# w_down in a hybrid decoder layer: one quarter loaded in pass 2, one ahead of the last residual sum, down products in the order of the loads

**Profiler page.** The page is one execution under the profiler, slowest core; times in us unless marked ns, Lnnn a source line. Parts: engine busy times, 40 slices in busy tenths (PEclk is TensorE's granted clock), DMA queues, the critical chain, the costliest instruction groups (busy, mean ns, idle before and its releaser), DMA issues.

```text
span 1148.0 us, 25737 instructions; the slowest of 8 cores (1131.3 to 1148.0 us)
## 1 busy us (share of the span) xinstructions
PE 1021.1 (89%) x9316; PEld 632.7 (55%) x9316; DVE 540.7 (47%) x1032; ACT 402.8 (35%) x880; POOL 263.5 (23%) x267
## 2 busy tenths in 40 slices
PE   0449689898999879999889898999999999999997
PEld 0326376675776668776667643444444444444464
DVE  4524666476568467876366422133223322332332
ACT  1214467666556414444234443003300330132011
POOL 1723343354334224443233310000000000000000
PEclk9979899999999989999999999899999999999999
DMA  9989568973286567554998899231033203310131
GB/s 175 171 149 196 97 136 173 179 172 91 76 164 141 135 130 150 161 167 148 203 226 237 203 214 191 68 115 57 1 110 110 56 18 112 110 38 28 55 93 56
DMA packets 120091, 146.70 MB, mean 128 GB/s; under 512 B 53512, under 2 KB 74632, under 8 KB 119968
## 3 DMA queue, kind: packets, MB, share of 16 engines
q1 hardware_dynamic: 86432, 89.08, 26.8%
q0 software_dynamic: 26624, 45.62, 25.3%
q10 hardware_dynamic: 6912, 10.36, 2.6%
HBM read 148.43 MB, written 42.21 MB: 166 GB/s over the span
## 4 chain that ended last, share of the span: by engine, by line
PE 70%; DVE 9%; issue 6%; POOL 6%; DMA 4%; ACT 2%; another core or an unknown queue 2%; SPq 1%; DVEq 1%; POOLq 0%; ACTq 0%
PE PS L1169 21%; PE PS L1146 19%; PE PS L1034 5%; PE PS L992 3%; POOL arena L2126 3%; PE PS L658 3%; PE PS L706 2%; PE PS L680 2%; PE PS L1053 2%; DMA arena<-xin 2%; PE PS L1076 2%; DMA h2d<-arena 1%; PE PS L1151 1%; POOL arena L2196 1%
## 5 line engine op out<-in xcount | busy, mean ns | idle before, releaser
L1169 PE MATMUL PS<-arena 128*128 128x512 bf16 x1088 | 240.2, 382 | 5.1 <-DMA arena<-w_down 5.1
L1146 PE MATMUL PS<-arena 128*128 128x512 bf16 x1024 | 221.8, 379 | 0.6 <-DMA arena<-h2d 0.6
L1169 PEld LDWEIGHTS PS<-arena 128*128 128x128 bf16 x1088 | 106.4, 98 | 131.5 <-issue 8.5
L1146 PEld LDWEIGHTS PS<-arena 128*128 128x128 bf16 x1024 | 100.1, 98 | 121.1 <-issue 0.7
L2032 DVE TENSOR_TENSOR arena<-arena 128x512 bf16<-128x512 bf16 x136 | 57.4, 425 | 151.0 <-ACT arena L1491 150.7
L1491 ACT ACTIVATE arena<-PS 128x512 bf16<-128x512 f32 x136 | 80.1, 596 | 136.1 <-PE PS L1146 120.8
L2310 POOL TENSOR_TENSOR arena<-arena 128x1 f32<-128x1 f32 x17 | 9.3, 549 | 468.8 <-DVE arena L2068 442.8
L1220 ACT ACTIVATE arena<-PS,arena 128x128 bf16<-128x128 bf16 x256 | 92.9, 472 | 40.6 <-PE PS L632 17.5
L1497 ACT ACTIVATE arena<-arena 128x1024 bf16<-128x1024 f32 x16 | 16.9, 1056 | 228.0 <-DVE arena L2064 228.0
L2061 DVE TENSOR_TENSOR arena<-PS,arena 128x1024 f32<-128x1024 f32 x16 | 19.6, 1225 | 135.7 <-PE PS L1169 128.6
L680 PE MATMUL PS<-arena 128*128 128x512 bf16 x272 | 65.8, 398 | 16.5 <-ACT arena L1352 15.0
(11 more groups left out here) (203 smaller groups left out, 1520.9 us busy)
## 6 DMA issues: line engine op xcount, KB each, us to landing
arena<-xin SPq DMA_DIRECT2D x34, 512.0 KB, 8.2
x1d<-arena SPq DMA_DIRECT2D x17, 512.0 KB, 5.6
arena<-x1d SPq DMA_DIRECT2D x17, 512.0 KB, 4.7
arena<-w_in POOLq DMA_DIRECT2D x4, 2048.0 KB, 35.8
arena<-w_ada POOLq DMA_DIRECT2D x8, 1024.0 KB, 14.1
arena<-w_up POOLq DMA_DIRECT2D x8, 1024.0 KB, 13.3
arena<-w_down POOLq DMA_DIRECT2D x4, 2048.0 KB, 43.4
yout<-arena SPq DMA_DIRECT2D x16, 512.0 KB, 3.0
```

The source lines that it names most:

```text
L1146: ins = e.matmul(bank(2 + i % 4), lhsT=wup[k][:, pos * 128:(pos + 1) * 128], rhs=hTq[:, :, k, :], start=k == 0, stop=k == 7)
L1169: ins = e.matmul(bank(b + hf), lhsT=hid_of(g, j, f), rhs=wdn(f)[:, hf * 512:(hf + 1) * 512], start=f == 0, stop=f == 31)
```

**Timings so far.**

| what | value |
|---|---|
| time, median of 3 runs | 1152.88 us (1151.01 to 1186.17) |
| profiled execution: its time, span of the slowest core | 1149.59 us, 1148.0 us (core 5) |
| spans of the cores | 1131.3 to 1148.0 us |
| TensorE (PE) busy | 1021.1 us, 89% |
| VectorE, ScalarE, GpSimd busy | 540.7, 402.8, 263.5 us |
| up products (L1146), x1024 | 240.2 us busy, 379 ns each |
| down products (L1169), x1088 | 240.2 us busy, 382 ns each |
| w_down loads, x4, 2048 KB in bfloat16 each | 43.4 us from issue to landing (median) |
| w_up loads, x8, 1024 KB in bfloat16 each | 13.3 us (median) |

**Task.**

```python
h = rms_norm(x, norm1_g) * (1 + sc1) + sh1
z = h @ w_in                                   # q, k, v, g, u, gate_r, gate_s
ret, ssm = retention(q, k, v), s5(u)           # with norms, gates, glu
merged = sigmoid(gate_r) * (ret @ w_br) + sigmoid(gate_s) * (ssm @ w_bs)
x = x + gt1 * (merged @ w_out)
h2 = rms_norm(x, norm2_g) * (1 + sc2) + sh2
ff = square(relu(h2 @ w_up)) @ w_down          # w_up 1024 x 4096, w_down 4096 x 1024, float32
x = x + gt2 * ff
y = rms_norm(x, norm_f_g)
```

**Change tried.** A function `load_wdn(e, c)` loads quarter c of w_down. Quarter 2 is issued by GpSimd in iteration 20 (iteration 3 of pass 2), after all products with wGs. Quarter 3 is issued after pass 2 as before, then quarter 0 ahead of `x1_2(16)` (it waits for the last branch products and merges of pass 2), quarter 1 between `x1_2(16)` and `front_rs(33)`. The down products of every tile go over the quarters in the order 2, 0, 3, 1. The first half of the first tile waits for each quarter ahead of its 8 products, and of each group's hidden values it waits for those of the quarter.

```diff
+        F_ORDER = (2, 0, 3, 1)
+        def load_wdn(e, c):
+            dst = (wdnL[:, 0:8, :], wdnL[:, 8:16, :], wdnH[:, 0:8, :], wdnH[:, 8:16, :])[c]
+            cast_load(e, dst, w_down[c * 1024:(c + 1) * 1024, :], d_wdn[c])
...
                 if T == 0:
                     e.wait_ge(p_ba, NT)
-                    for c in range(4):
-                        e.wait_ge(d_wdn[c], 32 if c < 3 else 48)
...
                 for hf in range(2):
-                    for f in range(32):
-                        if j == 0 and hf == 0 and f % 8 == 0:
-                            e.wait_ge(f_hid, 32 * g + (f + 8) * up_banks(g) // 32)
-                        ins = e.matmul(bank(b + hf), lhsT=hid_of(g, j, f), rhs=wdn(f)[:, hf * 512:(hf + 1) * 512], start=f == 0, stop=f == 31)
+                    for n, c in enumerate(F_ORDER):
+                        if T == 0 and hf == 0:
+                            e.wait_ge(d_wdn[c], 32 if c < 3 else 48)
+                        if j == 0 and hf == 0:
+                            e.wait_ge(f_hid, 32 * g + (8 * c + 8) * up_banks(g) // 32)
+                        for f in range(8 * c, 8 * c + 8):
+                            ins = e.matmul(bank(b + hf), lhsT=hid_of(g, j, f), rhs=wdn(f)[:, hf * 512:(hf + 1) * 512], start=n == 0 and f % 8 == 0, stop=n == 3 and f % 8 == 7)
...
+                if it == 20:
+                    e.wait_ge(p_gs, n_g2(TG))
+                    load_wdn(e, 2)
...
             e.wait_ge(p_gr, 2 * NT)
-            for i in range(2):
-                cast_load(e, wdnH[:, i * 8:(i + 1) * 8, :], w_down[2048 + i * 1024:2048 + (i + 1) * 1024, :], d_wdn[i])
+            load_wdn(e, 3)
+            e.wait_ge(p_bs, 2 * NT)
+            e.wait_ge(p_ms, 2 * NT)
+            load_wdn(e, 0)
             x1_2(16)
+            load_wdn(e, 1)
             front_rs(NT + 16)
-            cast_load(e, wdnL[:, 0:8, :], w_down[0:1024, :], d_wdn[2])
-            cast_load(e, wdnL[:, 8:16, :], w_down[1024:2048, :], d_wdn[3])
```

**Outcome.** Run time stayed within half a per cent, down by 0.48%.

The changed kernel takes 1145.38 us, median of 11 runs (1142.28 to 1146.87), the kernel before 1150.92 us in 11 runs. The ratio is 0.9952, 95% interval 0.994 to 0.9964: 5.5 us faster (4.1 to 6.9). That is far within 2%, and clear of the scatter. The profiled executions stand 5.15 us apart, 1149.59 and 1144.44 us. (The up products of the kernel before were busy for 221.8 us; the 240.2 us in the table ahead are those of the down products alone.)

The account below looks back on a forecast made before the run. The prediction took TensorE to do nearly all the work at the join of pass 2 and the MLP, idle 5.09 us for w_down. 1152.9 - 7.7 (wait and slower products) + 3 (pass 2) = 1148 us, range 1141 to 1155.

Parts of the forecast that it names:

- The wait goes altogether: First down products of the MLP: a quarter less to fetch saves some 16 us, only 5.09 us are missing, so no wait stays.
- The most that can be gained on this core is 7.7 us: Join of pass 2 and MLP: 5.09 us of TensorE idle for w_down plus 2.56 us of slower first-tile down products.
- That the early quarter is what brings the gain: w_down loads: taking one 4 MB quarter out of the 16 MB fetched after pass 2 should remove the 5.09 us wait.
- A price in pass 2 through late small transfers: Pass 2 near 474 us, transfer engines about half busy: the early quarter makes small transfers late, 3 us lost.
- the 3.27, 1.96 and 2.44 us behind the w_up loads: TensorE waits in the old trace where three w_up loads (6 MB) run from 547 us, partly on a retd load.
- The issues on GpSimd stay off the path: GpSimd: the extra transfer issues, about 1.1 us each, were to stay off the path.
- The sum: Whole kernel: 1152.9 us, less 7.7 us of gain, plus 3 us lost in pass 2, gives 1148 us.

**Why the prediction was right, and what it left out.**

The main cause: TensorE no longer waits for w_down at the first down products. On the slowest core before, the wait was 5.09 us, and a lower granted clock behind it cost 2.56 us; after, both are gone, and from the first up product to the end every core takes 482.2 or 482.3 us where the slowest took 490.1 us. Either half of the change alone, a quarter less to fetch or products in the order of the landings, takes away most or all of this wait. The time went from 1150.92 to 1145.38 us, by a ratio of 0.9952 (0.994 to 0.9964).

**The wait goes altogether: right.** The prediction reasoned that a quarter less to fetch is worth some 16 us of transfers, and that 5 us were missing. With the early quarter alone, the products in their old order behind one wait for everything, no core waited, and the kernel took 1144.71 us, a ratio of 0.9939.

**The most that can be gained on this core is 7.7 us: right for that core.** From the first up product of the MLP to the end, the slowest core is 7.9 us faster. The 2.56 us of lower clock came back with the 5.09 us of wait, as the term had it. The granted clock was 0.84 in the 5 us of the wait and 0.85 in the 17 us behind it, and is 1.00 in both now. In steps of 1 us it was 1.00 up to 717 us, 0.50 from 718 to 724 us and 1.00 again from 725 us. The Trainium skill, page "TensorE: Matmul & The Clock Gate", section "What's actually happening", has two levels, 1.2 and 2.4 GHz, with the lower one after idleness. The trace agrees, since 0.50 is half of full speed and came in the wait. But the 7.7 us are those of one core in one execution: on the eight cores this stretch became shorter by 2.7 to 13.8 us, and on the two others that began the MLP as late as the slowest by 4.8 and 3.6 us.

**That the early quarter is what brings the gain: not it alone.** The prediction gave no share to the order of the products. With the loads as before, and only the products in the order of the loads with a wait for each quarter, the kernel took 1145.61 us, a ratio of 0.9952, as with the whole change. The last quarter is read after 24 products, which took 5.34 us, so some 5 us of a late landing are covered. With the four waits but the products in their old order, the last quarter to land was read second and the ratio was 0.9984 (0.9966 to 1.0002). So the change takes the same wait away twice, and the two gains don't add: 5.5 us for the order, 7.0 us for the early quarter, 5.5 us for both, and their intervals overlap (3.5 to 7.6, 4.6 to 9.4 and 4.1 to 6.9 us).

**A price in pass 2 through late small transfers: right in kind, and as a term probably too large.** It was set at 3 us. The chain is there: the store of h2, the output of the second norm, that runs beside the early quarter takes 12.8 us and not 2.3, ScalarE waits 1.3 us for its buffer, TensorE 1.4 us for ScalarE, and the granted clock then falls, to 0.67 as a mean over 5 us. The step from one tile to the next is 18.2 us for 15.3 us on the slowest core, which begins the MLP 2.8 us later than the slowest core of the kernel before. But only some cores pay: three of eight have the old step. With the load added to the kernel before and nothing gained by it, the time rose by 0.6 us (-1.2 to 2.3); with two such loads by 2.7 us (0.2 to 5.1). So an added load cost about 1 us of the time, and 3 us lie outside the interval of the first of these runs. Why a step that is up to 4.8 us longer on one core moves the slowest core's time by so little was not settled. The mean over all eight cores hardly moves either (1142.8 us with the load added, 1143.0 us without). The starts of the MLP differ by 12 to 18 us between the cores of one execution in any case, and which core is last changes from run to run.

The waits from which the prediction judged this price were in part no price of a load. Of the 3.27, 1.96 and 2.44 us behind the w_up loads, the last stands ahead of the w_out products; ahead of the same products at 489.3 us, with no weight load under way, the kernel before waits 2.39 us too.

The Trainium skill, page "DMA: Bandwidth & Descriptors", section "Queues, rings and completion order", says that each transfer engine takes turns between its queues, packet by packet. The trace agrees in that both queues moved data side by side: in 480 to 485 us the queue of the small transfers 0.55 MB and that of the quarter 0.57 MB. The turns themselves are in no trace here. To the store of h2 that was of little help, as its 12.8 us ended at about 495.7 us, when the quarter's last packets came through too.

**The issues on GpSimd stay off the path: right.** The issue of the early quarter took GpSimd 0.97 us at 474.2 us, and its next work waited 8.01 us for VectorE. The issue between the last residual sum and the last norm took 0.91 us, and GpSimd still waited 0.97 us for VectorE behind it. What the changed order of the last issues is worth by itself was not separated: with the early quarter put back behind pass 2 and all else of the change kept, the ratio was 0.9961 (0.9941 to 0.9981), no better than the 0.9952 with the old issues and the products in the order of the loads.

**The sum.** 1152.9 - 7.7 + 3 = 1148 us was 2.6 us above the measured time. The base of the sum was the median of three runs, 1152.88 us, and eleven runs give 1150.92 us: that is 2.0 us of it. The forecast change, 4.7 us, lies within the measured 4.1 to 6.9 us. In that there is some luck: if the load costs nearer 1 us than 3, the gain was nearer 6.5 us than 7.7, and the two errors partly cancel. The runs don't fix the two terms more closely.

**What to carry to other kernels.**

Ahead of moving a weight load, look at the order in which its consumer reads the parts: reading them as they land, with a wait for each, covers as much lateness as there is work ahead of the last part (here some 5 us, with no transfer moved). Splitting a wait without changing the order covers only the work ahead of the part that lands last (here 8 products, 1.89 us). And two remedies for one wait don't add: price each by itself against what the wait and the lower clock behind it cost.

**What was not expected.**

Ahead of the small S5 products TensorE waited 1.41 us, and while it ran them the granted clock fell: 1.00 up to 501 us, 0.50 from 502 to 505 us. In the kernel before, without that wait, it stayed at 1.00 in the same stretch. The lower clock cost about as much as the wait: the step grew by 2.9 us. A step of 21.3 us for 15.3 us on the slowest core of one profile (the early quarter alone) went with a kernel time of 1146.42 us in that execution, still 4.5 us under the median of the kernel before beside it, 1150.94 us.

A bulk load of 4 MB didn't only make small transfers late. On SyncE, the issue of an x1 store at 488.5 us took 7.21 us, where the same issue of the kernel before took 0.32 us:

```profile
488.53 7.21 SPq L2462 DMA_DIRECT2D x1d<-arena  x1
499.36 0.33 SPq L2341 DMA_DIRECT2D arena<-xin  x1
```

The next loads of x, hT, ret and ts were issued from 499.36 us on, against 492.81 us before. The issue ended at 495.74 us, when the store of h2 had just landed and the quarter's last packets came through. What held it isn't shown by the trace.
